# Scores of a head pair in pieces of 512 keys, both heads together, and y tiles kept in the output rows

**Profiler page.** The page is one execution under the profiler, slowest core; times in us unless marked ns, Lnnn a source line. Parts: engine busy times, 40 slices in busy tenths (PEclk is TensorE's granted clock), DMA queues, the critical chain, the costliest instruction groups (busy, mean ns, idle before and its releaser), DMA issues. The chain is left out here.

```text
span 1048.8 us, 16106 instructions
## 1 busy us (share of the span) xinstructions
PE 973.2 (93%) x5590; PEld 841.2 (80%) x5590; DVE 562.3 (54%) x996; ACT 465.3 (44%) x901; POOL 329.8 (31%) x271
## 2 busy tenths in 40 slices
PE   4999999999999999989899999989987599999995
PEld 3888789898878989887789998778865478888874
DVE  5546656655766676556666656667654122223321
ACT  6435454444645443355455335555455312223222
POOL 3234552222445321244451214443005402111201
PEclk9999999999999999999999999999985589999998
DMA  7212112111111202121121111110053315354211
GB/s 247 58 56 84 58 48 62 49 34 46 68 59 35 80 21 62 32 72 66 38 57 47 42 41 58 68 51 30 28 164 132 115 31 165 121 161 124 90 61 40
DMA packets 98422, 76.16 MB, mean 73 GB/s; under 512 B 7394, under 2 KB 91618, under 8 KB 98210
## 3 DMA queue, kind: packets, MB, share of 16 engines
q1 hardware_dynamic: 97186, 70.89, 21.8%
q10 hardware_dynamic: 1152, 4.19, 1.3%
HBM read 61.69 MB, written 21.76 MB: 80 GB/s over the span
## 5 line engine op out<-in xcount | busy, mean ns | idle before, releaser
L682 PE MATMUL proj_bank<-h_hi,w_hi 128*128 128x384 f32 (+1 forms) x768 | 282.1, 367 | 0.0
L684 PE MATMUL proj_bank<-h_hi,w_lo 128*128 128x384 f32 (+1 forms) x768 | 253.9, 331 | 0.0
L683 PE MATMUL proj_bank<-h_lo,w_hi 128*128 128x384 f32 (+1 forms) x768 | 253.8, 330 | 0.0
L1377 DVE TENSOR_TENSOR split<-sc_bank,split 128x512 fp32r<-128x512 f32 (+1 forms) x160 | 101.8, 636 | 171.0 <-ACT split L1069 170.4
L682 PEld LDWEIGHTS proj_bank<-h_hi,w_hi 128*128 128x128 f32 x768 | 146.8, 191 | 23.2 <-issue 18.0
L683 PEld LDWEIGHTS proj_bank<-h_lo,w_hi 128*128 128x128 f32 x768 | 147.4, 192 | 3.2 <-issue 3.2
L1069 ACT ACTIVATE split<-sc_bank 128x512 fp32r<-128x512 f32 (+1 forms) x160 | 87.7, 548 | 134.3 <-PE sc_bank L792 129.4
L684 PEld LDWEIGHTS proj_bank<-h_hi,w_lo 128*128 128x128 f32 x768 | 146.6, 191 | 0.0
L1625 POOL TENSOR_TENSOR work<-work 128x896 f32<-128x896 f32 (+3 forms) x64 | 95.9, 1502 | 129.7 <-DVE work L1409 129.7
L792 PE MATMUL sc_bank<-consts,work 128*128 128x128 f32 x576 | 94.7, 285 | 12.6 <-DVE split L1377 8.7
L1409 DVE TENSOR_TENSOR_SCAN work<-work 128x896 f32<-128x896 f32 (+3 forms) x64 | 94.0, 1469 | 20.5 <-ACT work L1084 20.5
(11 more groups left out here) (161 smaller groups left out, 1637.7 us busy)
## 6 DMA issues: line engine op xcount, KB each, us to landing
w_raw<-in_w_in_dram SPq DMA_DIRECT2D x64, 256.0 KB, 2.9
out_dram<-stage SPq DMA_DIRECT2D x32, 192.0 KB
gated<-in_x_prompt_dram SPq DMA_DIRECT2D x8, 512.0 KB, 9.1
kc<-in_cache_k_sb_dram SPq DMA_DIRECT2D x64, 64.0 KB, 1.9
vc<-in_cache_v_sb_dram SPq DMA_DIRECT2D x64, 64.0 KB, 1.9
kc<-in_cache_k_dil_dram SPq DMA_DIRECT2D x32, 128.0 KB, 2.5
wo_raw<-in_w_out_dram SPq DMA_DIRECT2D x16, 256.0 KB, 2.6
vc<-in_cache_v_dil_dram SPq DMA_DIRECT2D x32, 128.0 KB
```

Of the source, the lines that this page charges most:

```text
L682: mm(o, w_hi[s][:, k, :], h_hi[:, k, c0:c0 + n_all], start=(k == 0), stop=False)
L683: mm(o, w_hi[s][:, k, :], h_lo[:, k, c0:c0 + n_all], start=False, stop=False)
L684: last = mm(o, w_lo[s][:, k, :], h_hi[:, k, c0:c0 + n_all], start=False, stop=(k == NK - 1))
L1377: ve.tensor_tensor(a_lo[:, k % 2, 0:n], turn_bank(name, ("T", k))[:, 0:n], a_hi[:, k % 2, 0:n].bitcast(F32), ALU.subtract).then_inc(low_se ...
```

**Timings so far.**

- median of 2 runs: 1050.02 us (1048.89 to 1051.14)
- the profiled execution: 1050.61 us
- its span, first to last instruction: 1048.8 us
- TensorE busy: 973.2 us, 5590 matmuls, mean granted clock 0.959
- VectorE, ScalarE, GpSimd busy: 562.3, 465.3, 329.8 us
- starts of the phases (first L1377 of each): 93.8, 189.0, 280.2, 377.8, 473.3, 569.2, 660.3, 748.5 us

**Task.**

```python
h = rmsnorm(x, pre_w)
q_sb, k_sb, v_sb, g_sb, q_dl, k_dl, v_dl, g_dl = split(h @ w_in)      # 8 heads of 64 in each branch
# stick-breaking branch, causal, s_pos < q_pos
z = q_sb @ k_sb.T * 64 ** -0.5 + bias
log_remain = reverse_cumsum(shift(log_sigmoid(-z)))                    # along the keys
a = where(mask, exp(log_sigmoid(z) + log_remain), 0); o_sb = a @ v_sb
# dilated branch: three windows (128,1), (512,4), (2048,16) with a slope by distance,
# joined by their denominators
o_dl = sum of softmaxes over the windows @ v_dl
y = concat(head_norm(o_sb) * silu(g_sb), head_norm(o_dl) * silu(g_dl))
out = x + rmsnorm(y @ w_out, post_w)
```

**Modification.**

**Scores.** PIECES replaces rows in score: a piece (n, c) is up to 512 keys of query block n, for both heads, head 0 into bank 0 and head 1 into bank 1, three products of head 0 and then three of head 1. There are 12 pieces a phase, at PIECE_SLOT; four are made ahead. ROWS and STEPS alternate the heads. `copied` counts 24 a phase.

**Mask.** The mask product is gone. VectorE copies the last 128 keys of each sb row with a scalar_tensor_tensor that takes the bias and the minimum with mask_t; the other keys as before. In dl a row of over 512 keys has two reductions, and one more instruction takes the smaller of the two minima.

**Room.** The heads' rows have tiles of their own in `work` (ROW_OFF, FREE_AT). `gated` shrinks to one tile for each branch. SyncE writes each finished half tile of y into the rows of the y_prompt output (keep) and reads seven tiles back for each block of tokens (load_y); the eighth is still in SBUF. The high and the low part of y are made with two instructions each. The tables of both heads have their own tile and load together.

**Order.** `shares` takes a factor, 1.2 for "late", by which the units are dealt out sooner.

```diff
-ROWS = [(h, n) for h in range(2) for n in (6, 7, 4, 5, 2, 3, 0, 1)]
-STEPS = [(h, g, c) for h in range(2) for g in (3, 2, 1, 0) for c in range(g + 1)]
+PAIRS = (6, 7, 5, 4, 3, 2, 1, 0)
+ROWS = [(h, n) for n in PAIRS for h in range(2)]
+PIECES = [(n, c) for n in PAIRS for c in range(n // 4 + 1)]
+STEPS = [(h, g, c) for g in (3, 2, 1, 0) for h in range(2) for c in range(g + 1)]
...
-OWN_ROWS = {1: 4, 2: 5, 4: 6, 5: 7, 8: 8, 11: 9, 15: 10, 18: 11, 20: 12, 22: 13, 23: 14, 25: 15}
-LEAD_ROWS = {28: 0, 31: 1, 35: 2, 38: 3}
+PIECE_SLOT = [-15, -12, -9, -6, 2, 5, 8, 11, 14, 17, 20, 22]
...
-            want = total * (x + 1) / len(own) - used
+            want = total * min(1.0, haste * (x + 1) / len(own)) - used
...
-"late": shares(UNITS_LATE, False)
+"late": shares(UNITS_LATE, False, 1.2)
...
+                if not (before(a, 1) and p == 0):
+                    pe.wait_ge(copied, NPIECES * a + 2 * p)
+                cols = piece_columns(p)
+                qq, kk = slice(P * n, P * n + P), slice(512 * c, 512 * c + cols)
+                for h in range(2):
+                    for x, (q, k) in enumerate(((q_hi, k_hi), (q_hi, k_lo), (q_lo, k_hi))):
+                        rows = slice(HD * h, HD * h + HD)
+                        last = mm(sc_bank[:, h, 0:cols], q[br][rows, qq], k[br][rows, kk], start=(x == 0), stop=(x == 2))
+                        if x == 2:
+                            last.then_inc(scored, 1)
...
+                    if kind == "sb":
+                        b, past = small[:, 20 + h:21 + h], cols - P if final else cols
+                        if past:
+                            ins = ve.tensor_scalar(row[:, 0:past], sc_bank[:, h, 0:past], b, LINEAR, ALU.add, ALU.min)
+                        if final:
+                            ins = ve.scalar_tensor_tensor(row[:, past:cols], sc_bank[:, h, past:cols], b, mask_t[:], ALU.add, ALU.min)
+                        ins.then_inc(copied, 1)
...
+            def keep(ph, br, i, j):
+                c = 1 - j
+                sp.wait_ge(gated_set, 2 * (ph - 1) + j + 1)
+                dst = mixed[bass.ds(i + 4 * br, 1), :, 4 * c:4 * c + 4, :].rearrange("e p t c -> (e p) t c")
+                sp.dma_start(dst, gated[:, br, chunk_of(ph, j)].rearrange("p (t c) -> p t c", t=4)).then_inc(y_kept, 16)
```

More of the change, by code:

```diff
@@ L167, in shares @@
     return [[]] * start + out
-SHARE = {"first": shares(UNITS_FIRST[FIRST_V:], True), "main": shares(UNITS, False), "late": shares(UNITS_LATE, False), "last": [last_units(s) for s in range(NS)]}
+SHARE = {"first": shares(UNITS_FIRST[FIRST_V:], True), "main": shares(UNITS, False), "late": shares(UNITS_LATE, False, 1.2), "last": [last_units(s) for s in range(NS)]}
 def finished(units):
@@ L502, in projection_traffic @@
                         store_rows(ph, br, i, kind, j)
+                    elif kind == "M":
+                        if not before(ph, 2):
+                            keep(ph, br, i - 1, j)
                     elif kind in TILE and j == 0:
@@ L885, in attention @@
                         turn_rows(ph, s // 2, units, units_before)
-                    for off, r in rows_at(s, 0):
-                        if off == 0 or lead:
-                            score(*row_of(kind, i, off), r)
+                    for off, p in pieces_at(s):
+                        if lead if off else not first:
+                            score(*row_of(kind, i, off), p)
                     project(ph, SHARE[units][s], units, units_before)
@@ L1132, in attention @@
                     for off, r in rows_at(s, 1):
-                        if off == 0 or not last:
+                        if not (last if off else first):
                             soften(*row_of(kind, i, off), r)
@@ L1138, in attention @@
                         k_, i_ = row_of(kind, i, off)
-                        if k_ == "sb" and not (off == 1 and last):
+                        if k_ == "sb" and not (last if off else first):
                             probability(i_, r)
@@ new lines, in copy_scores @@
+                for h in range(2):
+                    r = ROWS.index((h, n))
+                    when, step = FREE_AT[h, n]
+                    if c == 0 and not (before(a, 1) and when < 0):
+                        dve.wait_ge(turned, NSTEPS * (a + when) + step)
+                    dve.wait_ge(scored, NPIECES * a + 2 * p + h + 1)
+                    row = row_tile(r)[:, 512 * c:512 * c + cols]
+                    if kind == "sb":
[5 more added lines that the diff above has]
+                        ins.then_inc(copied, 1)
+                        continue
+                    hold(dve, "dve")
+                    low = small[:, 4 + r % 4:5 + r % 4] if c == 0 else small[:, r % 4:r % 4 + 1]
+                    at = 1024 - P * (n + 1) + 512 * c
+                    ins = ve.tensor_tensor_reduce(out=row, in0=sc_bank[:, h, 0:cols], in1=tables[:, h, at:at + cols],
+                                                  scale=1.0, scalar=3.0 * FAR, op0=ALU.add, op1=ALU.min, accum_out=low)
+                    ins.then_inc(row_min if c == 1 else copied, 1)
@@ L1486, in attention @@
                         low_part(ph - 1, s // 2, units)
-                    for off, r in rows_at(s, 0):
-                        if off == 0 or not last:
-                            copy_scores(*row_of(kind, i, off), r)
+                    for off, p in pieces_at(s):
+                        if not (last if off else first):
+                            copy_scores(*row_of(kind, i, off), p)
                     for off, r in rows_at(s, 2):
-                        if off == 0 or not last:
+                        if not (last if off else first):
                             running_sum(*row_of(kind, i, off), r)
```

227 lines of the change are left out of this document (110 added, 117 removed).

**Outcome.** The kernel now needs 3.8% less time.

The changed kernel takes **1010.25 us** (1010.24 to 1010.26, two runs) against 1050.02: a ratio of 0.9621, interval 0.9577 to 0.9666. The forecast was 1007. The profiled execution has a span of 1008.5 us, 40.3 less than before. That 1007 lies so near is luck: TensorE saved far more than forecast, and nearly all of the surplus came back as waits, so that two errors of some 35 and 40 us cancel.

The account below looks back on a forecast made before the run. TensorE's instruction stream was taken to bound seven of the eight attention phases, busy 636.5 of 654.7 us. From 1050.6 us, -28.2 -10.9 -6.4 -5 +6 +1 = -43.5 gave 1007, range 992 to 1034.

Parts of the forecast that it names:

- The mask product: Stick-breaking phases, TensorE: dropping 64 mask matmuls amid 64-row score products, 0.44 us each, takes off 28.2 us.
- Fewer groups: Attention phases, TensorE: 96 groups of score products instead of 128; 28 counted at 0.39 us each, 10.9 us gained.
- Overlap of the heads: Score products, TensorE: head 1's first product starts sooner after head 0's third, 6.4 us gained; bounds 0 and 15.5.
- Full overlap: Rival for the score products: head 1's first starts with head 0's third, 15.5 us instead of 6.4; 998 us, chance 0.17.
- No overlap at all: Rival for the score products: heads do not overlap, the gain is mask and groups only; 1014 us, chance 0.06.
- More waits: Seven phases: TensorE waits more behind VectorE's added copies and reductions, 6 us lost; bounds 0 and 35.
- The handoff of the banks: Rival: each of 96 pieces waits 0.87 us for copies to free both score banks, 83 us; 1084 us, chance 0.03.
- The last phase: Last phase: SyncE's list and the gates come earlier, so the output weights start sooner, 5 us gained; attention savings there hidden.
- the small rest: y stored and read back, its parts split in two, first read after the last output weight: together 1 us lost.
- VectorE becomes the bound: Rival for the attention phases: all 35 us of VectorE's added work lands on the path; 1036 us, chance 0.13.
- Score products that wait over 20 us: Sign of a wrong forecast: score products wait for work copies more than 20 us in total.
- low parts over 40: Sign of a wrong forecast: TensorE's waits for low parts exceed 40 us.

Follow-up runs that it names:

- the mended kernel: Changed kernel with the cached-window copies cut in 128 rows of 4 KB and GpSimd's split of V's weights four slots later: 983.00 us, 0.9359 of the kernel before.

**Why the prediction was right, and where its steps were wrong.**

The time is right to 3 us, and faster, which came, had 0.84 of the chances. The steps hold for the mask and the groups as far as TensorE's stream goes, and for the start of the tail. Two terms are wrong by far, and they cancel. Term by term:

**The mask product, -28.2.** Right in size on TensorE (28.4 measured), wrong as a term of the end: alone it is worth about 12 us. I had read 18 us of idle time in 654.7 as "the end moves with TensorE's instruction stream" and carried every saving over one to one. The first 28 us taken off TensorE raised its idle time by 16.

**Fewer groups, -10.9.** Right on TensorE: 131.5 us of score time without the mask product become 125.4 with 96 serial pieces, which is 6.1 us. The way in and the first product behind lie outside that count, 0.10 and 0.11 us by the earlier trace rows, and 32 groups of these are 6.7 more: 12.8 in eight phases, where my price gives 32 x 0.39 = 12.5. What it is worth at the end was not tried alone.

**Overlap of the heads, -6.4, bounds 0 to 15.5.** The step that failed: "only head 0's third and head 1's first can, since the six stand in this order". All three pairs run together; the stream loses 45.1 us, some 41 of them ahead of the last phase. A piece of 512 columns took 0.90 us, below all three values that I had named (1.48, 1.36 and 1.59). My upper bound of 15.5 was too low by a factor of near 3, as I had taken program order as a limit that no row had shown. "Full overlap", 998 us, fell with it: it was full overlap of one pair. "No overlap at all" fell too. (Two slips in the working change nothing: 2.1 x 7.3 is 15.3, and 6 x 0.12 + 2 x 0.06 is 0.84.)

**More waits, +6.** Failed in size and, for the most part, in place. In the seven phases TensorE's idle time grew by 38.6 us, and its busy time carries some 10 us of half clock (9.7 went away in the mended kernel). Of the 38.6, 32.4 are waits for exponentials. All but some 5 of them are GpSimd's, standing before weights that land late behind narrow copies (4.9 are left in the mended kernel). Nothing in my text names SyncE's copies, although the landing was as late in the trace before: an idle engine's lateness is not in a list of TensorE's waits.

VectorE and the score banks, where I had looked for the cover, are the smaller part: low parts before value products from 0.8 to 12.2 us, value transposes from nothing to 5.5, against which the transposes of probabilities wait for low parts 2.8 us instead of 8.7. The "12.4 today" of my text was a misreading: 11.7 of it stand in the last phase, which I had left out of the count elsewhere. The handoff of the banks did not happen. Mending copies and GpSimd's order is worth 27 us, but 37.0 us of idle time are left, 18.8 more than in the kernel before. So +6 was too low even with weights in time.

**The last phase, -5.** Right: ScalarE's first output weight came 30.7 us after the phase began (31 forecast, 36.5 before) and the sixteenth 37.0 later (37). The gain to the end is larger, 8.8 us with the small rest, for which I had +1; from the sixteenth output weight to the end it is 227.0 before and 223.8 now. Where those 3 us come from was not tried.

**The sum.** For the seven phases I had -39.5, and they gave -31.7; for the rest -4, and it gave -8.8. TensorE saved 28.4+12.8+45.1 = 86 us of stream in all phases, and the end saw 40. Ahead of the last phase it is 28.4+11.2+41.2 = 81 (28 of the 32 groups, 7.3 of the 8 phases), where I had 45.5; the trace's 70.3 us of busy time and the 10 of half clock give the same. Of my signs of a wrong forecast one came to its limit: the clock in the seven phases is 0.95. "Score products that wait over 20 us" and "low parts over 40" did not come, and the first output tile does not wait for y_in (ScalarE's part of it, at 791.9 us, has no wait in the timeline).

"VectorE becomes the bound" (1036) is refuted as put: its busy time in the seven phases rose by 8.4 us, where seven eighths of my 35 are some 30. The lengths of its instructions there sum to 23.6 us more (449.2 before, 472.8 now), but most of that lies over one another. A trace of the rival is there, in the low parts.

**What to carry to other kernels.**

When the engine that bounds is idle for only a few per cent, still ask how far behind it the next chain is: here the first 28 us off TensorE were worth 12. List every load that lands late, waited for or not, and look at its neighbours in the queue; here the two transfers with outer dimension 2 held up loads and stores behind them, and moving them only chose the victim, while cutting them in 128 rows took them out of the way. Read waits by window before you use them as a price: the largest one of the kernel before stood in a stage that did not count. For products on different halves of the array, take overlap of all of them as the upper bound; here their order made no difference. And price what the stream saves apart from what the end sees.

**What the runs showed of the hardware.**

**Matmuls on different halves overtake.** Written as three and three, they start as pairs 0 to 21 ns apart, at the pace of one half: 0.90 us for six of 512 columns against 1.58 on one half. The Trainium skill, "TensorE: Matmul & The Clock Gate", Part 3, says that matmuls keep program order in start and end; head 1's first starts here 0.33 us ahead of head 0's second, which is written before it, so the trace disagrees, and the measurement decides.

**Narrow DRAM-to-DRAM transfers.** Two of 1 MB with outer dimension 2 take 40 us, with two packets of 64 KB in flight. Loads issued 12 us behind them take 30.4 us to land instead of 3. As four transfers of 128 rows of 4 KB, with up to 16 packets in flight, they are over in 7 to 9 us, and the loads land in 2.9.

**The price of a stall.** After 9 us with 0.88 us of work the granted clock is 0.50; work begins at 310.85 and the clock is back at 1.00 by 318. The mended kernel, with fewer such stretches, has 10 us less busy time for the same matmuls.
